# Eight-core decoder layer: constants made on the chip, three gathers moved, gathered rows turned by 64 partitions

**Profile.** The page is one execution under the profiler, slowest core; times in us unless marked ns, Lnnn a source line. Parts: engine busy times, 40 slices in busy tenths (PEclk is TensorE's granted clock), DMA queues, the critical chain, the costliest instruction groups (busy, mean ns, idle before and its releaser), DMA issues.

```text
span 445.7 us, 8593 instructions; the slowest of 8 cores (438.0 to 445.7 us)
## 1 busy us (share of the span) xinstructions
PE 353.5 (79%) x3692; PEld 247.7 (56%) x3692; DVE 180.7 (41%) x359; ACT 177.2 (40%) x327; POOL 95.2 (21%) x92
## 2 busy tenths in 40 slices
PE   0396979979995989984656457589989999999954
PEld 0364767758875778430212126378767676776511
DVE  3973243449669787410103639908920000000000
ACT  2631242136527794200102034279535564655200
POOL 1200000006820000000000325311934444544000
PEclk9999889989999999987575757599989999999969
DMA  8999999999999999999999999998999999999981
GB/s 183 313 336 339 334 341 340 296 335 328 335 335 332 347 332 339 335 336 331 330 341 337 341 323 330 335 336 289 320 324 338 332 322 346 341 320 324 336 321 79
DMA packets 21747, 142.95 MB, mean 321 GB/s; under 512 B 3646, under 2 KB 3903, under 8 KB 4840
## 3 DMA queue, kind: packets, MB, share of 16 engines
q1 hardware_dynamic: 11996, 83.27, 56.1%
q0 software_dynamic: 9216, 58.52, 39.1%
q10 hardware_dynamic: 498, 0.63, 0.6%
HBM read 150.72 MB, written 0.28 MB: 339 GB/s over the span
## 4 chain that ended last, share of the span: by engine, by line
PE 46%; DMA 41%; DVE 5%; issue 3%; ACT 2%; SPq 2%; POOL 0%; POOLq 0%; ACTq 0%; DVEq 0%
DMA ring<-in_tiles 34%; PE bank L743 14%; PE bank L434 8%; PE bank L753 7%; DMA slot<-in_peer_v,rows_once 7%; PE bank L789 5%; PE bank L766 2%; PE bank L420 2%; PE bank L421 2%; PE bank L424 2%; PE bank L448 1%; DVE ring_lo L1087 1%; SPq L389 1%; DVE probs L1180 1%; PE bank L776 1%
## 5 line engine op out<-in xcount | busy, mean ns | idle before, releaser
L1012 ACT COPY rowsT<-bank 128x512 f32<-128x512 f32 x128 | 66.9, 605 | 25.8 <-PE bank L743 20.9
L743 PEld LDWEIGHTS bank<-consts,slot 128*128 128x128 f32 x512 | 60.1, 148 | 22.1 <-issue 21.2
L743 PE MATMUL bank<-consts,slot 128*128 128x128 f32 x512 | 67.9, 288 | 3.9 <-issue 3.3
L420 PE MATMUL bank<-h_hi,w_hi 128*128 128x256 f32 x128 | 40.4, 315 | 30.1 <-DVE ring_lo L1087 30.1
L1495 POOL DMA_INDIRECT slot<-in_peer_v,rows_once x32 | 35.4, 1107 | 67.2 <-PE bank L743 49.4
L420 PEld LDWEIGHTS bank<-h_hi,w_hi 128*128 128x128 f32 x128 | 27.8, 217 | 36.1 <-DVE ring_lo L1087 20.1
L789 PE MATMUL bank<-slot,own_weight 128*32 128x512 f32 x256 | 37.8, 663 | 9.0 <-DMA slot<-in_peer_v,rows_once 8.9
L838 ACT CAST w_hi<-ring 128x1024 fp32r<-128x1024 f32 x24 | 24.4, 1045 | 50.4 <-DMA ring<-in_tiles 48.8
L448 PE MATMUL bank<-ring,hnT 128*32 128x256 f32 x256 | 25.7, 552 | 18.2 <-DMA ring<-in_tiles 17.5
L753 PE MATMUL bank<-rowsT,hnT 128*32 128x128 f32 x1024 | 36.8, 280 | 4.1 <-issue 4.1
L1433 DVE TENSOR_TENSOR own_weight<-own_weight,acted 128x32 f32<-128x32 f32 x32 | 6.0, 213 | 83.4 <-ACT acted L1025 83.4
(11 more groups left out here) (291 smaller groups left out, 510.7 us busy)
## 6 DMA issues: line engine op xcount, KB each, us to landing
ring<-in_tiles SPq DMA_DIRECT2D x76, 1024.0 KB, 29.6
xT<-in_xT SPq DMA_DIRECT2D x4, 512.0 KB, 8.5
small<-in_small SPq DMA_DIRECT2D x1, 922.0 KB, 25.8
bias<-bias_rows ACTq DMA_DIRECT2D x4, 128.0 KB, 9.6
slot<-in_peer_v,rows_once POOLq DMA_INDIRECT x32
slot<-in_peer_u,rows_once POOLq DMA_INDIRECT x26
out<-y_rows SPq DMA_DIRECT2D x1, 256.0 KB, 2.1
consts<-in_const SPq DMA_DIRECT2D x1, 193.0 KB, 16.6
```

Of the source, the lines that this page charges most:

```text
L420: pe.matmul(dst, hi[:, at], h_hi[:, c], start=(c == 0), stop=False)
L743: mm = pe.transpose(bank[:, b, P * (c % 4):P * (c % 4 + 1)], slot[SLOT_OF[n]][:, P * c:P * (c + 1)], eye)
L1012: act.copy(rowsT[i % 2][:, 4 * b:4 * (b + 1)].rearrange("p c r -> p (c r)"), bank[:, b])\
```

**Old kernel.**

| what | value |
|---|---|
| time, median of 3 runs | 446.68 us (445.34 to 448.62) |
| time of the profiled execution | 447.48 us |
| its span, slowest core (core 3) | 445.7 us |
| spans of the eight cores | 438.4, 439.3, 438.0, 445.7, 443.5, 445.3, 441.6, 442.7 us |
| PE, DVE, ACT, POOL busy | 79%, 41%, 40%, 21% of the span |
| moved by the core's DMA engines | 142.95 MB, mean 321 GB/s |
| of it the gathers' queue | 58.52 MB, 39.1% of 16 engines' span |
| DMA share in 40 slices, in tenths | 8999999999999999999999999998999999999981 |
| chain that ended last | PE 46%, DMA 41%, DVE 5% |

**Computes.**

```python
def peer(h, w_query, sub_keys, expert_u, expert_v):
    q = jnp.einsum('btd,dq->btq', h, w_query).reshape(b_, t_, PEER_HEADS, 2, PEER_HALF)
    s = jnp.einsum('bthpc,pkc->bthpk', q, sub_keys)
    s1, i1 = lax.top_k(s[..., 0, :], PEER_TOPK)          # 16 of 128
    s2, i2 = lax.top_k(s[..., 1, :], PEER_TOPK)
    cand = (s1[..., :, None] + s2[..., None, :])         # 256 sums
    top_s, pos = lax.top_k(cand, PEER_TOPK)
    ids = jnp.take_along_axis(cand_id, pos, axis=-1)     # 8 heads x 16 experts a token
    g = jax.nn.softmax(top_s, axis=-1)
    a = gelu(jnp.einsum('nd,nkd->nk', hx, expert_u[e])) * ge
    return jnp.einsum('nk,nkd->nd', a, expert_v[e])      # rows of 2048 float32
```

**Modification.** Three things are changed. The identity, the sums over quarters (`same`) and the counting row (`iota`) are no longer loaded with the constants: POOL and DVE make them, and the first load of the constants begins at `pair`. In the order of gathers and uses three more `peer_v` items stand ahead of the 17th `peer_u` item. The places of `peer_v` are turned by 64: partition p of a `peer_v` buffer gets the row that stood at p + 64 (modulo 128), so DVE writes a second index table, ACT writes the dots with their halves exchanged, and the counting row `lane` is turned too.

```diff
-U_ALONE = 12
+U_ALONE, V_MORE = 12, 3
 GATHERS = [("u", _i) for _i in range(U_ALONE)]
-for _i in range(ITEMS - U_ALONE):
+for _i in range(HALF - U_ALONE):
     GATHERS += [("v", _i), ("u", U_ALONE + _i)]
-GATHERS += [("v", _i) for _i in range(ITEMS - U_ALONE, ITEMS)]
+GATHERS += [("v", HALF - U_ALONE + _i) for _i in range(V_MORE)]
+for _i in range(HALF):
+    GATHERS += [("v", HALF - U_ALONE + V_MORE + _i), ("u", HALF + _i)]
+GATHERS += [("v", _i) for _i in range(ITEMS - U_ALONE + V_MORE, ITEMS)]
...
-                    sp.dma_start(consts[:, 0:FEW_AT], const_in[:, 0:FEW_AT]).then_inc(const_in_s, 16)
+                    sp.dma_start(consts[:, PAIR_AT:FEW_AT], const_in[:, PAIR_AT:FEW_AT]).then_inc(const_in_s, 16)
...
-                pe.wait_ge(const_in_s, 16)
-                pe.wait_ge(ones_set, 1)
+                pe.wait_ge(ones_set, 3)
...
-                act.copy(dots[i % DOT_BUFS][:], bank[:, DOT_BANK, 0:P]).then_inc(dots_out, 1)
+                across = dots[i % DOT_BUFS][:].rearrange("p (h r) -> p h r", h=2)[:, ::-1]
+                act.copy(across, bank[:, DOT_BANK, 0:P].rearrange("p (h r) -> p h r", h=2)).then_inc(dots_out, 1)
...
+            dve.wait_ge(ones_set, 1)
+            link(dve.tensor_scalar(eye, eye, 0.0, None, ALU.is_equal))
+            same = con("same").rearrange("p (q t) -> p q t", q=QUARTERS)
+            link(dve.tensor_reduce(same[:, 0], eye.rearrange("p (q t) -> p t q", q=QUARTERS), AX.X, ALU.add))
+            dve.tensor_copy(same[:, 1:QUARTERS], along(same[:, 0], QUARTERS - 1, OWN)).then_inc(ones_set, 1)
...
-                dve.scalar_tensor_tensor(out=rows_once[:, HALF * u:HALF * (u + 1)], in0=dup[:], scalar=SKIP,
-                                         in1=row_id[:, u], op0=ALU.mult, op1=ALU.add).then_inc(once_ready, 1)
+                mine = slice(HALF * u, HALF * (u + 1))
+                link(dve.scalar_tensor_tensor(out=rows_once[:, mine], in0=dup[:], scalar=SKIP, in1=row_id[:, u],
+                                              op0=ALU.mult, op1=ALU.add))
+                for h in range(2):
+                    ins = dve.tensor_copy(rows_across[P // 2 * h:P // 2 * (h + 1), mine],
+                                          rows_once[P // 2 * (1 - h):P // 2 * (2 - h), mine])
+                ins.then_inc(once_ready, 1)
...
+            pool.iota(eye, [[1, P]], base=0, channel_multiplier=-1, allow_small_or_imprecise_dtypes=True).then_inc(ones_set, 1)
...
-                                            bass.IndirectOffsetOnAxis(ap=rows_once[:, i:i + 1], axis=0),
+                                            bass.IndirectOffsetOnAxis(ap=(rows_once if kind == "u" else rows_across)[:, i:i + 1],
+                                                                      axis=0),
                                             bounds_check=EXPERTS - 1, oob_is_err=False)\
```

More of the change, by code:

```diff
@@ L86 @@
 SKIP = 2.0 * EXPERTS
-U_ALONE = 12
+U_ALONE, V_MORE = 12, 3
 GATHERS = [("u", _i) for _i in range(U_ALONE)]
-for _i in range(ITEMS - U_ALONE):
+for _i in range(HALF - U_ALONE):
     GATHERS += [("v", _i), ("u", U_ALONE + _i)]
-GATHERS += [("v", _i) for _i in range(ITEMS - U_ALONE, ITEMS)]
+GATHERS += [("v", HALF - U_ALONE + _i) for _i in range(V_MORE)]
+for _i in range(HALF):
+    GATHERS += [("v", HALF - U_ALONE + V_MORE + _i), ("u", HALF + _i)]
+GATHERS += [("v", _i) for _i in range(ITEMS - U_ALONE + V_MORE, ITEMS)]
 USES = [("u", _i) for _i in range(U_ALONE)]
-for _i in range(ITEMS - U_ALONE):
+for _i in range(HALF - U_ALONE):
     USES += [("u", U_ALONE + _i), ("v", _i)]
-USES += [("v", _i) for _i in range(ITEMS - U_ALONE, ITEMS)]
+USES += [("v", HALF - U_ALONE + _i) for _i in range(V_MORE)]
+for _i in range(HALF):
+    USES += [("u", HALF + _i), ("v", HALF - U_ALONE + V_MORE + _i)]
+USES += [("v", _i) for _i in range(ITEMS - U_ALONE + V_MORE, ITEMS)]
 WHOLE_ITEMS = 6
@@ L134 @@
                          ("causal", OWN), ("cmp_valid", NCMP), ("valid", T), ("bucket", SPAN), ("ones", P), ("heads", P)))
-FEW_AT, CONST_IN_N = CONST["valid"][0], CONST["ones"][0]
+PAIR_AT, FEW_AT, CONST_IN_N = CONST["pair"][0], CONST["valid"][0], CONST["ones"][0]
 SMALL_N = _place(SMALL, (("out_g", DC), ("q_g", 1), ("k_g", 3), ("rel", HEADS),
@@ L265, in peer_layer @@
         found_f = sb("found_f", H + 2 * K + 320, [P, HALF])
+        rows_across = sb("rows_across", H + 2 * K + 832, [P, ITEMS], U32)
         found_back = sb("found_back", H + 2 * K + 960, [P, HALF])
@@ L812, in _ @@
                     add_experts(i)
-                    if i == ITEMS - U_ALONE:
+                    if i == ITEMS - U_ALONE + V_MORE:
                         take_dots(ITEMS - 1)
                         sum_dots(ITEMS - 2, ITEMS - 1)
-                    if i == ITEMS - U_ALONE + 1:
+                    if i == ITEMS - U_ALONE + V_MORE + 1:
                         sum_dots(ITEMS - 1, ITEMS)
@@ L1291, in _ @@
                .then_inc(hn_ready, 1)
-            dve.wait_ge(lanes_set, 2)
+            dve.wait_ge(lanes_set, 4)
             link(dve.scalar_tensor_tensor(out=name_of[:], in0=eye[0:2 * TOPK, 0:TOPK], scalar=float(KEYS),
@@ L1396, in share_out @@
                     dve.wait_ge(spread_ready, 1)
-                dve.tensor_tensor(at_item[:], along(lane[:, 0:ITEMS], HALF, ITEMS), over(home_at[:, u, 1], HALF, ITEMS),
+                dve.tensor_tensor(at_item[:], along(lane[:, P // 2:P // 2 + ITEMS], HALF, ITEMS), over(home_at[:, u, 1], HALF, ITEMS),
                                   ALU.is_equal)
@@ L1465, in _ @@
             pool.wait_ge(valued, 1)
-            pool.iota(lane[:], [[1, P]], base=0, channel_multiplier=0, allow_small_or_imprecise_dtypes=True)\
+            for h in range(2):
+                pool.iota(lane[:, P // 2 * h:P // 2 * (h + 1)], [[1, P // 2]], base=P // 2 * (1 - h), channel_multiplier=0,
+                          allow_small_or_imprecise_dtypes=True).then_inc(lanes_set, 1)
+            pool.iota(con("iota"), [[1, TOPK]], base=0, channel_multiplier=0, allow_small_or_imprecise_dtypes=True)\
                 .then_inc(lanes_set, 1)
```

**Outcome.** About level: a run takes 0.32% less time than it did.

The changed kernel takes 446.07 us (median of 42 runs) against 447.3 us: ratio 0.9968, 95% interval 0.9956 to 0.998, or about 1.4 us by that ratio. Two of the 42 runs (453.0 and 454.0 us) fell in a slower state, with a lower clock on one die, and every ratio and span by core in this document leaves such runs out. The profiled execution took 444.74 us; its slowest core is core 4 with 442.9 us, and core 3, the slowest of before, takes 441.1 us there.

What follows compares the result with a forecast made beforehand. The DMA engines were taken to bound the kernel almost throughout, the last peer_v gathers ending it. Terms: 446.7 - 3 (turn) - 0.5 (constants) + 0.3 (DVE copies) = 443.5 us; predicted 443.3 us, range 439.0 to 447.5.

Steps and rivals of the forecast that it cites:

- the turn's term: At the DMA tail: turning peer_v by 64 pairs each engine's excess with another's, winning about half of 6.3 us, say 3 us.
- the 6.3 us: Core 3's DMA tail: level engines would end near 435.0 us, 6.3 us sooner.
- another core might take the slowest one's place: At the kernel's end: the slowest of eight cores may not win in full; no size was given.
- The constants' 0.5 us: Constants' load: shrinks from 193 KB to 25 KB; 0.17 MB at the mean 321 GB/s is 0.5 us less.
- The order at nothing: Three moved gathers: worth nothing, as the 19th still waits for unit 1's ids and the queue behind stays full.
- DVE's 0.3 us: At the 19th gather: DVE's two more copies hold it up by some 0.3 us.
- The other side: Turn keeps rows on their engine or pairs excess with excess, and PE falls behind: near 449 us; slower given 0.08.

**Why the prediction was right in direction and wrong in size.**

**What held.** The prediction said that the DMA engines end the kernel, that they do not finish together because skipped rows fall unevenly on them, and that turning `peer_v` by half the partitions pairs one engine's excess with another's. The runs bear this out. The turn alone took 440.0 us against 441.5 us (ratio 0.997), as good as the whole change beside it (439.94 us); leaving the places straight, with all else changed, gave 0.9989, exchanging them only in blocks of 32 partitions within each half 0.9985. On one chip these two kernels took 440.8 us on the mean, and two that exchange the halves but lack one of the other parts took 439.6 us. So the turn, worth 1.2 to 1.3 us in these comparisons, is the main cause of the measured 1.4 us. That an engine serves places of one half alike, and not just any neighbours, is what the exchange in blocks of 32 speaks for: core 6 stood at 437.7 us with it, as with the places straight (437.8 us), and came to 435.3 us with the turn alone (438.6 us before).

**The step that failed: the size of the turn's term.** It was given as "about half of the 6.3 us, say 3 us": level engines would have ended core 3's tail 6.3 us sooner in the one execution that was read, and half of that was expected, without a reason for the half. The turn alone measured 1.5 us (440.0 against 441.5 us).

On core 3 the 3 us are not far off: it gains 2.2 us on the mean of the four kernels with the turn, which are the whole change, the turn alone, and the change with the old order or with the constants loaded (438.6 to 436.4 us). But the time is that of the slowest core, and before the change three cores stood within 0.6 us of each other on the two chips of the experiments: core 3 at 438.6, core 6 at 438.6 and core 7 at 438.0 us. Core 6 gained 3.3 to 4.6 us, core 3 about 2.2 us, core 7 between -0.2 and 0.7 us, mean 0.2 us. Core 7 was the slowest core in 9 of 52 executions before and in 35 of 47 with the turn. That is where the expected gain went: off the path, as core 7 took over. On the chip of the result it is half so: over 42 executions of the changed kernel there core 7 (mean span 443.2 us) was the slowest in 19 and core 3 (443.1 us) in 17. Core 3, at 445.7 us in the one profiled execution before, had come down to core 7 and no further.

The prediction said in words that another core might take the slowest one's place, but took nothing off its sum for it; the other cores' spans stood in the profile (core 5 at 445.3, core 4 at 443.5 and core 7 at 442.7 us, below core 3's 445.7). It forecast 3.4 us (446.7 to 443.3 us) and 1.4 us were measured. The 443.3 us are also 0.2 us below its own sum of 443.5 us, without a reason, and the range of 439.0 to 447.5 us held the time before as well as the time after, so that the measured time fell into it says little.

**Why the cores differ.** Which rows are skipped differs from core to core, and so does what the turn pairs. The Trainium skill, page "DMA: Bandwidth & Descriptors", section on the descriptor swizzle, gives an engine eight partitions of a 128-partition transfer, all in one half: four neighbours and the four that lie 32 further. Counting the rows that the reference's ids leave unskipped by that assignment is an estimate of the fullest engine's rows: core 3 goes from 466 to 459, core 6 from 466 to 451, core 7 from 464 to 460, and blocks of 32 change no core's count. The count's total for core 3 is 7142 rows of 8 KB, or 58.51 MB; its gathers' queue moved 58.52 MB. At 0.39 us a row (that queue held 39.1% of 16 engines' 445.7 us for these rows) the turn would save an estimated 2.7, 5.9 and 1.6 us. A row takes less when few engines are left: with the places straight, core 6 near its end moved 49 GB/s at a DMA share of 0.12, which is 0.32 us a row on one engine, and by that the estimates are 2.2, 4.8 and 1.3 us. The runs agree in order (means of 2.2, 3.9 and 0.2 us), and in that blocks of 32 bring no such gain. The tail of core 6 agrees too: by the count its two fullest engines have 466 and 462 rows and the next 448, an estimated 4.5 us for two engines alone and 1.3 us for one. With the places straight its DMA share stood at 0.12 to 0.14, two engines of 16, for 4 us, and at 0.09 in the next 2 us. With the turn the three fullest have 451, 450 and 449 rows, and the share fell from 0.42 to 0.03 within 4 us. No record in the traces names the engine of a row.

**The constants' 0.5 us.** Not resolved. With the turn in place and the constants loaded the ratio was 0.9967, for the changed kernel 0.9963; both intervals are about 0.002 to either side. The two kernels with all of the change but the exchange of the halves came out at 0.9989 and 0.9985; together they lie 0.6 us below the kernel before (95% interval 0.1 to 1.1), with cores 3 and 6 about 1 us shorter and core 7 as it was. So the other parts do bring something there, near the 0.2 us that the sum had for them (0.5 less 0.3) or above it; whether it is the smaller load or the order was not separated.

**The order at nothing, and DVE's 0.3 us.** With the old order put back the gain stayed (0.9958). The 19th gather, whose buffer waits for unit 1 in either order, still waited 14.96 us, and DVE's copies were 0.17 us each, two for each unit; what they cost at the end was not measured by itself.

**The other side.** The way to a slower kernel, excess paired with excess or PE falling behind, did not come about: no core's mean span grew by more than 0.8 us in any kernel with the turn, which is within what these means scatter (95% about 0.7 to 1.4 us to either side).

**Left open.** Cores 4 and 7 gain less than the count of rows would give (about 0 and 0.2 us against estimates of 2.0 and 1.6 us), and core 5 gains more (2.5 against 1.6 us); what holds their end was not settled.

**What to carry to other kernels.**

When the DMA share falls in steps at the end, the engines are uneven, and the area of the tail gives the most that levelling can win on that core. The gain of the kernel is only the drop of the largest span over all cores after the change: work the term out for every core that stands within it, not for the slowest in one execution. Where two gathers skip the same places, their skips can be set on different engines by an exchange of places; here that was worth 3.9 us on core 6 and 0.2 us on core 7. Such an exchange must be tried against one that should do nothing, as the exchange of blocks of 32 partitions within each half did here.

**What the runs showed of the hardware that was not expected.**

PE's clock took part in the end. The windows (stretch; busy us by engine; clock; DMA share; GB/s) and then the timeline of core 4, the slowest in the profiled execution of the changed kernel:

```profile
432.00:434.00 2.00, 0.97 (x11) 0.30 (x8) 0.00 (x0) 0.00 (x0) 0.00 (x0) 1.00 0.29 123
434.00:436.00 2.00, 1.01 (x8) 0.29 (x8) 0.00 (x0) 0.00 (x0) 0.00 (x0) 0.79 0.13 53
436.00:438.00 2.00, 2.00 (x16) 0.38 (x8) 0.00 (x0) 0.00 (x0) 0.00 (x0) 0.50 0.06 25
438.00:440.00 2.00, 1.73 (x13) 0.29 (x8) 0.21 (x1) 0.00 (x0) 0.00 (x0) 0.86 0.00 0
```

```profile
433.05 1.13 PE L795 MATMUL bank<-slot,own_weight 128*32 128x512 f32 x8 [1.03 <-DMA slot<-in_peer_v,rows_across]
435.17 4.56 PE L795 MATMUL bank<-slot,own_weight 128*32 128x512 f32 x24 [0.99 <-DMA slot<-in_peer_v,rows_across]
```

PE had waited for rows about half of the time, the granted clock fell to 0.50 (1.2 of 2.4 GHz), and then the last three items came without a wait between them. They took 4.56 us and ended at 439.7 us, where three at 1.13 us would take 3.4 us. Not all of these 1.2 us were the clock's: rows still came until about 438.1 us, one or two engines' worth (DMA share 0.13 and then 0.06, and nothing from 438 to 440 us). At 1.13 us an item the last one would have waited for them and ended near 439.2 us, so the clock cost that core an estimated 0.5 us at most.
